# Neighbourhood attention in a fused network: scores and exponentials three pairs ahead, probabilities scaled in place, plain transposes

## The chip, the cores and the metric

The kernel runs on one core of one Trainium2 chip. The metric is device time in microseconds (us) of the whole program; lower is better. The kernel before took 2819.57 us (median of 3 runs, 2819.53 to 2821.28). One core has five engines that run their own instruction queues in order and meet at semaphores: TensorE (PE), VectorE (DVE), ScalarE (ACT), GpSimd (POOL) and SyncE (SP, which only issues transfers here).

## The reference, cut to what matters

The program is a stack of 16 sublayers on 256 tokens of width 1024, all in float32. Layer 1 has the neighbourhood attention, the only sublayer whose computation the change touches. It has 16 heads of 64 values; the 256 tokens are 4 rows of 64 columns, and each token may look at 16 columns around its own, in all 4 rows, with a relative bias:

```python
q, k, v = jnp.split(h @ w_in, 3, axis=-1)
q = _rms_norm(q.reshape(shp), q_norm)
k = _rms_norm(k.reshape(shp), k_norm)
...
s = jnp.einsum('bqhd,brkhd->bhqrk', q_r, k_blk).astype(jnp.float32) * scale
s = jnp.where(col_mask[:, None, :], s + bias, NEG_INF)
p = jax.nn.softmax(s.reshape(B, NA_HEADS, GRID_W, win_r * GRID_W), axis=-1)
return jnp.einsum('bhqrk,brkhd->bqhd', p, v_blk)
```

With 4 rows and a window of 8 rows, every query sees all 256 keys, so each head is a 256x256 softmax with a mask and a bias. After it come the product with `w_out` (1024x1024) and the residual.

## The kernel before, in words

Weights arrive in units of 512 KB in a ring of 6 buffers (SP, line 587). ACT copies each unit to a rounded high part (`high`, line 1484), DVE subtracts to get the low part (`low`, line 2070), and TensorE multiplies with high and low parts, three products for each tile (`three`, lines 724 to 726). Up to 7 units are held split. `splits(n)` on ACT and on DVE issues all units up to tile n at that place of the queue. In the program of an attention sublayer the tiles are numbered 0 to 15: 0 to 7 are queries and keys, 8 to 11 the values, 12 to 15 `w_out`.

The neighbourhood attention (`na` in each engine's program) has these stages. First eight tiles of queries and keys, each normalised by head: TensorE sums the squares (line 1115), DVE and ACT make the inverse root, and DVE writes the normalised tile (line 2526, semaphore `p_out`). Then four value tiles, which TensorE writes to PSUM banks 4 and 5 in turn and ACT saves (line 1833, two copies for each tile, semaphore `p_v`). Then the attention itself over 8 pairs of heads. For each head h:

- TensorE: scores, two products with 256 columns (line 1122). They go to one of four banks (0, 1, 6, 7), so a pair's banks are free for the pair two later once the maxima of the first are out.
- POOL: bias plus column mask, two additions of 128x256 (line 677), into one of two buffers (the bias of head h+2 waits for the maximum of head h).
- DVE: scores times scale plus bias, from PSUM into one of two buffers (line 2531), then the negated maximum by row (line 2499, semaphore `s_max`). Call this pair of instructions `scores(h)`.
- ACT: the exponentials with their sums, two instructions and two reads of the accumulator (line 1767, semaphore `s_exp`), into one of four homes.
- DVE: reciprocal of the sums (line 2480). ACT: identity times the reciprocal, two instructions (`inverse_diagonal`, line 1782).
- TensorE: four products of a 128x128 block of exponentials with such a scaled diagonal (line 1141), which transposes and normalises in one. ACT copies the result to SBUF (`turned`, line 1790).

For each pair TensorE multiplies with the values (line 1154) into bank 4 or 5, and DVE splits the output: a high part (line 2092) and, after it, a low part (line 2094, semaphore `s_saved`). The product with `w_out` starts when 7 pairs are saved.

Another attention (MLA, layer 2) uses the same three functions in another form: there DVE scales the exponentials in place (`inverse_sums`, lines 2482 and 2485) and TensorE uses plain transposes (line 1143).

Before the change the scores of pair 0 stand behind the second value tile and those of pair 1 behind the fourth; ACT issues the exponentials of heads 0 and 1 between the splits of tile 13 and the save of the last value tile. DVE splits tiles 11 and 12 before `scores(0)`, and tile 13 behind `scores(1)`.

Of the kernel before, what the change touches and what calls it, by code (L numbers as in the profile page):

```python
# [13 lines left out]
P = 128  # L14
# [24 lines left out]
NA_ROWS, NA_COLS = 15, 31  # L39
MLA_H, MLA_QK, MLA_NOPE, MLA_ROPE, MLA_V = 16, 96, 64, 32, 64  # L40
# [64 lines left out]
def build(nc, A, out, subs=None):  # L105
# [41 lines left out]
    with ExitStack() as ctx:  # L147
# [27 lines left out]
        inv_diag = junk.rearrange("p (a b n) -> p a b n", a=2, b=TT)  # L175
# [80 lines left out]
        s_inv = sem("s_inv")  # L256
# [31 lines left out]
        at_s, na_b = (xn[:, c, :].rearrange("p (a b t) -> p a b t", a=2, b=TT) for c in range(2))  # L288
        na_e, na_e2 = wc(T), wc(T)
        assert wc.at <= NA_R0  # L290
# [18 lines left out]
        def conv_bias(s, j, gu, f):  # L309

            return col(2 * j + Par.CB + subs[s][1] * 48 + 24 * gu + f)

# [403 lines left out]
        def _(pe):  # L716
# [410 lines left out]
            def softmax_attention(s, q_of, k_of, at_v, at_p, at_pT, early=False):  # L1127
# [3 lines left out]
                def turned(h):  # L1131
# [26 lines left out]

                scores_of_pair(1, q_of, k_of)
                for g in range(1, pairs + 2):  # L1160
                    if early and g + 1 < pairs:
                        pe.wait_ge(s_max, h0 + 2 * g)
                        scores_of_pair(g + 1, q_of, k_of)
                    if g >= 2 and early:
                        values(g - 2)
                    if g <= pairs:
                        turned(2 * g - 2)
                    if g >= 2 and not early:
                        values(g - 2)
                    if not early and g + 1 < pairs:  # L1170
# [5 lines left out]
            def na(s):  # L1176
# [13 lines left out]
                for j in range(4):  # L1190
# [7 lines left out]
                softmax_attention(s, part(na_q), part(na_k), na_v, na_p, na_pT, early=True)  # L1198
                w_out(s, base[s] + 12)

            def mla(s):
# [141 lines left out]
                softmax_attention(s, q_of, k_of, ml_v, ml_p, ml_pT)  # L1343
# [127 lines left out]
        def _(act):  # L1471
# [291 lines left out]
            def softmax_exps(s, src, scale_of, at_p):  # L1763
                def exps(h):
                    act.wait_ge(s_max, heads_before(s) + h + 1)
                    for tt in range(TT):
                        act.activation(at_p[:, h % 4, tt, :], src(h, tt), ACT.Exp, scale=scale_of(h, tt),
# [1150 lines left out]
```

## Time and profile before

| what | value |
|---|---|
| median of 3 runs | 2819.57 us |
| the profiled execution's own time | 2818.18 us |
| its span | 2816.4 us |
| PE busy | 2742.7 us (97%) |
| DVE busy | 2009.7 us (71%) |
| ACT busy | 1570.1 us (56%) |
| POOL busy | 101.1 us (4%) |
| mean share of full TensorE clock | 0.995 |

The 1.8 us between the span and the execution's own time lie around the program. All times of day below are microseconds from the start of the span. The value tiles of the neighbourhood attention run to about 848, its attention from 849.00 to 886.2, where the first product with `w_out` starts. A busy time counts an instruction from its start to its modelled end, and neighbours on one engine overlap a little: the distance from start to start is what one instruction costs its queue. An idle time in square brackets stands before the instruction, with the one that ended it.

### The profile page before, as it was taken

How to read it: one execution, taken by the hardware profiler on the slowest of the kernel's cores; microseconds unless marked ns; L12 is line 12 of the kernel's file. 1: busy time of each engine (PE TensorE's matmuls, PEld its weight loads, DVE VectorE, ACT ScalarE, POOL GpSimd, SP SyncE). 2: the span in 40 equal slices, each digit the busy share in tenths (PEclk: the TensorE clock that was granted, in tenths of full speed). 3: DMA queues.
4: the chain of work that ended last, by engine and by line, in shares of the span. 5: the costliest groups of instructions: out<-in, count | busy, mean ns of one | idle time of the engine just before them, and what ended most of it. 6: DMA issues, size and time to landing. Idle time of an engine off the chain costs nothing.

```text
span 2816.4 us, 41348 instructions
## 1 busy us (share of the span) xinstructions
PE 2742.7 (97%) x16708; PEld 2391.3 (85%) x16708; DVE 2009.7 (71%) x2587; ACT 1570.1 (56%) x2242; POOL 101.1 (4%) x147
## 2 busy tenths in 40 slices
PE   8999989999999999999999999999999999999998
PEld 7889878888897888888888888998788878888887
DVE  6668876676666667667766676688766778867887
ACT  5556555555557555545655455565544756655664
POOL 0000000010012000001100000000000100000000
PEclk9999999999999999999999999999999999999999
DMA  8555446676552655653345566543565456544562
GB/s 260 185 164 164 124 132 195 187 212 192 171 165 76 209 182 187 194 185 102 111 151 185 186 191 191 157 151 113 166 193 177 153 185 203 189 159 140 177 232 93
DMA packets 406258, 478.04 MB, mean 170 GB/s; under 512 B 16634, under 2 KB 332820, under 8 KB 406068
## 3 DMA queue, kind: packets, MB, share of 16 engines
q1 hardware_dynamic: 404244, 469.07, 52.8%
q0 software_dynamic: 1632, 6.25, 0.8%
q8 instruction: 133, 2.18, 0.3%
q14 instruction: 57, 0.47, 0.1%
q10 hardware_dynamic: 192, 0.08, 0.0%
HBM read 474.29 MB, written 1.05 MB: 169 GB/s over the span
## 4 chain that ended last, share of the span: by engine, by line
PE 89%; DVE 6%; ACT 2%; issue 2%; POOL 1%; DMA 0%; ACTq 0%; POOLq 0%; DVEq 0%
PE Wk L733 28%; PE Wk L740 15%; PE Y L724 10%; PE Y L725 10%; PE Y L726 10%; PE Wk L724 4%; PE Wk L726 3%; PE Wk L725 3%; DVE w_lo L2070 2%; PE Y L857 1%; PE Y L1048 1%; PE Y L1154 1%; PE Wk L1141 0%; DVE work L2272 0%; PE Y L1061 0%
## 5 line engine op out<-in xcount | busy, mean ns | idle before, releaser
L2070 DVE TENSOR_TENSOR w_lo<-ring,w_hi 128x1024 fp32r<-128x1024 f32 (+2 forms) x910 | 1062.3, 1197 | 310.7 <-ACT w_hi L1484 309.1
L1484 ACT ACTIVATE w_hi<-ring 128x1024 fp32r<-128x1024 f32 (+1 forms) x894 | 899.8, 1037 | 315.1 <-PE Wk L740 216.2
L733 PE MATMUL Wk<-xT,w_hi 128*128 128x512 f32 x3584 | 904.4, 392 | 3.1 <-DVE xT L2181 1.8
L733 PEld LDWEIGHTS Wk<-xT,w_hi 128*128 128x128 f32 x3584 | 647.7, 189 | 122.1 <-issue 4.9
L740 PEld LDWEIGHTS Wk<-xT,w_lo 128*128 128x128 f32 x3584 | 494.4, 190 | 38.7
L740 PE MATMUL Wk<-xT,w_lo 128*128 128x256 f32 x3584 | 505.9, 282 | 0.0
L724 PE MATMUL Y<-w_hi,hid_hi 128*128 128x512 f32 x936 | 368.6, 394 | 8.0 <-issue 4.1
L725 PE MATMUL Y<-w_lo,hid_hi 128*128 128x512 f32 x936 | 365.9, 391 | 0.0
L726 PE MATMUL Y<-w_hi,hid_lo 128*128 128x512 f32 x936 | 364.9, 390 | 0.0
L1585 ACT ACTIVATE work<-Wk 128x512 f32<-128x512 f32 x224 | 133.1, 594 | 249.6 <-PE Wk L740 249.6
L724 PE MATMUL Wk<-xT,w_hi 128*128 128x256 f32 x736 | 214.9, 292 | 0.9 <-DVE xT L2181 0.9
L724 PEld LDWEIGHTS Y<-w_hi,hid_hi 128*128 128x128 f32 x936 | 177.0, 189 | 43.3 <-DVE hid_lo L2226 4.7
L726 PEld LDWEIGHTS Y<-w_hi,hid_lo 128*128 128x128 f32 x936 | 176.6, 189 | 37.5
L726 PE MATMUL Wk<-xT,w_lo 128*128 128x256 f32 x736 | 208.1, 283 | 0.0
L725 PE MATMUL Wk<-xT,w_hi 128*128 128x256 f32 x736 | 208.0, 283 | 0.0
L725 PEld LDWEIGHTS Y<-w_lo,hid_hi 128*128 128x128 f32 x936 | 177.2, 189 | 32.5
L1591 ACT ACTIVATE hid_hi<-work 128x512 fp32r<-128x512 f32 x112 | 70.8, 632 | 222.9 <-DVE work L2224 121.0
L2226 DVE TENSOR_TENSOR hid_lo<-work,hid_hi 128x512 fp32r<-128x512 f32 x112 | 77.6, 693 | 106.0 <-ACT hid_hi L1591 106.0
L724 PEld LDWEIGHTS Wk<-xT,w_hi 128*128 128x128 f32 x736 | 140.7, 191 | 6.0 <-issue 2.7
L725 PEld LDWEIGHTS Wk<-xT,w_hi 128*128 128x128 f32 x736 | 141.0, 192 | 1.1 <-issue 1.0
L726 PEld LDWEIGHTS Wk<-xT,w_lo 128*128 128x128 f32 x736 | 140.8, 191 | 0.0
L2248 DVE TENSOR_TENSOR work<-Wk,work 128x512 f32<-128x512 f32 x88 | 60.8, 691 | 82.2 <-ACT work L1585 82.2
(315 smaller groups left out, 3123.5 us busy)
## 6 DMA issues: line engine op xcount, KB each, us to landing
ring<-in_ffn_w_gu SPq DMA_DIRECT2D x352, 512.0 KB, 4.5
ring<-in_ffn_w_down SPq DMA_DIRECT2D x224, 512.0 KB, 4.6
ring<-in_ffn_w_up SPq DMA_DIRECT2D x96, 512.0 KB, 5.8
ring<-in_hg_w_in SPq DMA_DIRECT2D x80, 512.0 KB, 3.7
ring<-in_na_w_in SPq DMA_DIRECT2D x24, 512.0 KB, 4.3
ring<-in_hg_w_out SPq DMA_DIRECT2D x16, 512.0 KB, 4.0
ring<-in_lru_w_in SPq DMA_DIRECT2D x16, 512.0 KB, 4.5
ring<-in_kv_w SPq DMA_DIRECT2D x16, 512.0 KB, 5.1
```

Source lines behind the costliest of these rows:

```text
L724: pe.matmul(o, l_hi, r_hi, start=first, stop=False)
L725: pe.matmul(o, l_hi, r_lo, start=False, stop=False)
L726: return pe.matmul(o, l_lo, r_hi, start=False, stop=last)
L733: pe.matmul(o[f], hi[:, c:c + P], xT_both[:, k, :], start=k == 0, stop=False)
L740: mm = pe.matmul(o[f][:, 0:T], lo[:, c:c + P], xT_hi[:, k, :], start=False, stop=k == KD - 1)
L857: mm = pe.transpose(part_bank(tt, n)[:, k * P:(k + 1) * P], x[:, tt, a:a + P], ident)
L1484: act.activation(*both[-1], ACT.Copy).then_inc(hi_done, 1)
L1585: act.activation(o[:, m, :, :], halves_of(m, 1), ACT.Copy).then_inc(rest_saved, 1)
L1591: act.activation(hid_hi[:, h, :], ff_hid[:, h, :], ACT.Copy).then_inc(hidden_high, 1)
L2070: ins = dve.tensor_tensor(l, r, h.bitcast(F32), ALU.subtract)
L2226: dve.tensor_tensor(hid_lo[:, h, :], ff_hid[:, h, :], hid_hi[:, h, :].bitcast(F32), ALU.subtract)\
L2248: step(dve.tensor_tensor(wide(ff_hid[:, h, :]), halves_of(1, 0), ff_rest[:, 1, :, :], ALU.add))
```

## The change

- TensorE's transposes in the neighbourhood attention become plain ones, as in MLA. `inverse_diagonal` on ACT is gone, and DVE scales the exponentials in place with two `tensor_scalar` for each head, as MLA does.
- The exponentials get six homes (`NA_AHEAD`). Exponentials of head h wait for the transposes of head h-6.
- Scores of pair 0 are issued after the first value tile (and wait there for the last normalised key tile, `p_out`), those of pairs 1, 2 and 3 after the second, third and fourth; pairs 2 and 3 wait for the maxima of pairs 0 and 1. In the loop TensorE does, for pair g: transposes of both heads, values of pair g-1, scores of pair g+4.
- ACT does the exponentials of heads 0 and 1, 2 and 3, 4 and 5 ahead of the saves of value tiles 1, 2 and 3 (counted from 0), each behind the splits of one tile. In the loop it copies the transposes of head h and then does the exponentials of head h+6. It also makes the high part of the output now (`high_of`); DVE only the low part (`low_of`).
- DVE's order is: splits up to tile 11, `scores(0)`, and then for h from 1 to 15 `scores(h)`, `inverse(h-1)`, with the splits of tile 12 behind h=1 and of tile 13 behind h=3, and a `low_of` behind h=11, 13 and 15; then `inverse(15)` and the other five `low_of`.
- POOL's program and the transfers are unchanged.

```diff
+NA_AHEAD = 6
...
                         for tt in range(TT):
                             o = bank(2 + h % 2)[:, kk * T + tt * P:kk * T + (tt + 1) * P]
-                            p = at_p[:, h % 4, tt, kk * P:(kk + 1) * P]
-                            if early:
-                                mm = pe.matmul(o, p, inv_diag[:, h % 2, tt, :], start=True, stop=True)
-                            else:
-                                mm = pe.transpose(o, p, ident)
+                            mm = pe.transpose(o, prob(h)[:, tt, kk * P:(kk + 1) * P], ident)
...
+                if early:
+                    for g in range(pairs):
+                        turned(2 * g)
+                        turned(2 * g + 1)
+                        if g:
+                            values(g - 1)
+                        if g + 4 < pairs:
+                            pe.wait_ge(s_max, h0 + 2 * g + 6)
+                            scores_of_pair(g + 4, q_of, k_of)
+                    values(pairs - 1)
+                    return
...
                     v_product(base[s] + 8 + j, bank(4 + j % 2))
-                    if j == 1:
+                    if j == 0:
                         pe.wait_ge(p_out, u0 + 8)
-                        scores_of_pair(0, part(na_q), part(na_k))
+                    elif j >= 2:
+                        pe.wait_ge(s_max, heads_before(s) + 2 * j - 2)
+                    scores_of_pair(j, part(na_q), part(na_k))
                 pe.wait_ge(p_v, v0 + 8)
...
-                def inverse_diagonal(h):
-                    act.wait_ge(s_inv, h + 1)
-                    if h >= 2:
-                        act.wait_ge(s_turned, h0 + h - 1)
-                    for tt in range(TT):
-                        act.activation(inv_diag[:, h % 2, tt, :], ident, ACT.Copy, scale=a_stat(3, h)[:, tt:tt + 1])\
-                            .then_inc(s_prob, 1)
...
+                if high_of is not None:
+                    for g in range(pairs):
+                        for h in (2 * g, 2 * g + 1):
+                            turned(h)
+                            if h + NA_AHEAD < NA_H:
+                                exps(h + NA_AHEAD)
+                        if g:
+                            high_of(g - 1)
+                    high_of(pairs - 1)
+                    return
...
+                def high_of(g):
+                    act.wait_ge(s_out, heads_before(s) + 2 * g + 2)
+                    o = bank(4 + g % 2)[:, 0:T].rearrange("p (a t) -> p a t", a=TT)
+                    act.activation(backwards(xT_hi[:, g:g + 1, :]), o, ACT.Copy).then_inc(s_high, 1)
                 for j in range(4):
                     splits(base[s] + 10 + j)
-                    if j == 3:
-                        exps(0)
-                        exps(1)
+                    if j:
+                        exps(2 * j - 2)
+                        exps(2 * j - 1)
                     act.wait_ge(unit_done, units_to(base[s] + 9 + j))
...
+            def inverse_sums(s, h, p):
+                dve.wait_ge(s_exp, 2 * (heads_before(s) + h + 1))
+                r = a_stat(3, h)
+                step(dve.reciprocal(r, a_stat(2, h)))
+                for tt in range(TT):
+                    dve.tensor_scalar(p[:, tt, :], p[:, tt, :], r[:, tt:tt + 1], None, ALU.mult).then_inc(s_prob, 1)
...
+                def low_of(g):
+                    dve.wait_ge(s_high, saves_before(s) + g + 1)
+                    hi, lo = (backwards(a[:, g:g + 1, :]) for a in (xT_hi, xT_lo))
+                    dve.tensor_tensor(lo, bank(4 + g % 2)[:, 0:T].rearrange("p (a t) -> p a t", a=TT),
+                                      hi.bitcast(F32), ALU.subtract).then_inc(s_saved, 1)
-                splits(base[s] + 12)
+                splits(base[s] + 11)
                 scores(0)
-                scores(1)
-                splits(base[s] + 13)
-                softmax_attention(s, scores, split=TT)
+                for h in range(1, NA_H):
+                    scores(h)
+                    inverse(h - 1)
+                    if h in (1, 3):
+                        splits(base[s] + 12 + h // 2)
+                    if h >= 11 and h % 2:
+                        low_of((h - 11) // 2)
+                inverse(NA_H - 1)
+                for g in range(3, NA_H // 2):
+                    low_of(g)
```

## Rows read from the trace of the kernel before

**Rows 1.** The page's first line.

```profile
span 2816.4 us, 41348 instructions
```

**Rows 2.** The chain of waits from 855.5 to 886.3, shares by line.

```profile
by line: PE Wk L1141 38.9%; PE Y L1154 27.5%; ACT work L1790 9.2%; ACT work L1767 8.2%; PE Y L1122 7.6%; issue 5.5%; PE Wk L1122 3.5%; PE Y L724 1.4%; ACTq L1780 0.1%
```

**Rows 3.** Timeline of PE: start, duration, engine, line, operation, count, idle before.

```profile
835.23 1.13 PE L1122 MATMUL Wk<-work 64*128 64x256 f32 x8
...
849.00 1.14 PE L1122 MATMUL Y<-work 64*128 64x256 f32 x8 [0.93 <-ACT work L1833]
...
865.15 2.29 PE L1141 MATMUL Wk<-junk,work 128*128 128x128 f32 x16
...
869.47 2.29 PE L1141 MATMUL Wk<-junk,work 128*128 128x128 f32 x16
...
885.17 1.08 PE L1154 MATMUL Y<-work 128*64 128x256 f32 x8 [0.69 <-ACT work L1790]
```

**Rows 4.** Timeline of ACT, a value save, one round of a head, last copy.

```profile
835.33 0.84 ACT L1833 ACTIVATE work<-Y,stat 128x256 f32<-128x256 f32 x2 [2.55 <-PE Y L726]
...
859.18 0.58 ACT L1790 ACTIVATE work<-Wk 128x512 f32<-128x512 f32 x1
859.65 0.69 ACT L1782 ACTIVATE junk<-cst,stat 128x128 f32<-128x128 f32 x2
860.24 0.50 ACT L1767 ACTIVATE work<-xn,stat 128x256 f32<-128x256 f32 x1
...
861.22 0.69 ACT L1782 ACTIVATE junk<-cst,stat 128x128 f32<-128x128 f32 x2
...
884.52 0.60 ACT L1790 ACTIVATE work<-Wk 128x512 f32<-128x512 f32 x1 [0.30 <-PE Wk L1141]
```

**Rows 5.** Timeline of DVE, value tiles and one output.

```profile
830.20 0.75 DVE L2526 SCALAR_TENSOR_TENSOR work<-Wk,na_gain,work 128x512 f32<-128x512 f32 x1 [1.36 <-ACT work L1761]
...
837.15 2.36 DVE L2070 TENSOR_TENSOR w_lo<-ring,w_hi 128x1024 fp32r<-128x1024 f32 x2 [2.92 <-ACT w_hi L1484]
839.43 0.68 DVE L2531 SCALAR_TENSOR_TENSOR xn<-Wk,xn 128x512 f32<-128x512 f32 x1
840.14 0.69 DVE L2499 TENSOR_REDUCE stat<-xn 128x2 f32<-128x512 f32 x1
840.75 0.68 DVE L2531 SCALAR_TENSOR_TENSOR xn<-Wk,xn 128x512 f32<-128x512 f32 x1
...
857.35 0.42 DVE L2094 TENSOR_TENSOR xT<-Y,xT 128x256 fp32r<-128x256 f32 x1
857.69 0.68 DVE L2531 SCALAR_TENSOR_TENSOR xn<-Y,xn 128x512 f32<-128x512 f32 x1
```

**Rows 6.** Timeline of PE in the MLA attention, plain transposes of two heads.

```profile
1393.57 1.04 PE L1143 MATMUL Wk<-cst,xn 128*128 128x128 f32 x8
```

**Rows 7.** Timeline of DVE in the MLA attention, scaling in place.

```profile
1386.19 0.16 DVE L2482 RECIPROCAL stat<-stat 128x2 f32<-128x2 f32 x1
1386.38 0.62 DVE L2485 TENSOR_SCALAR xn<-xn,stat 128x256 f32<-128x256 f32 x2
1386.91 0.68 DVE L2664 TENSOR_REDUCE stat<-Wk 128x2 f32<-128x512 f32 x1
```

**Rows 8.** Timeline of POOL, the biases of two heads.

```profile
840.91 2.66 POOL L677 TENSOR_TENSOR xn<-work,cst 128x256 f32<-128x256 f32 x4 [48.59 <-DVE stat L2499]
```

**Rows 9.** Timeline of DVE beside POOL, a split while biases are made.

```profile
787.76 1.73 DVE L2070 TENSOR_TENSOR w_lo<-ring,w_hi 128x1024 fp32r<-128x1024 f32 x1 [0.20 <-ACT w_hi L1484]
```

**Rows 10.** Timeline of POOL in the same stretch, its second bias instruction.

```profile
788.37 1.67 POOL L677 TENSOR_TENSOR xn<-work,cst 128x256 f32<-128x256 f32 x1
```

**Rows 11.** One line's instructions: ns min/median/max, first and last start, shapes.

```profile
L2309 DVE TENSOR_SCALAR work<-work x8: 693/694/697, 218.1 to 1935.9; 128x1024 f32<-128x1024 f32 x8
```

**Rows 12.** Timeline of PE in the MLA sublayer, behind a gap.

```profile
1327.49 1.27 PE L1281 MATMUL Y<-work,cst 64*128 64x512 f32 x3 [2.13 <-DVE work L2593]
```

**Rows 13.** A stretch: us, busy PE PEld DVE ACT POOL, clock, DMA share, GB/s.

```profile
1328.29:1331.70 3.41, 3.41 (x15) 2.94 (x14) 1.88 (x3) 3.38 (x8) 0.00 (x0) 0.50 0.00 0
```

More of the change, by code:

```diff
@@ L288, in build @@
         at_s, na_b = (xn[:, c, :].rearrange("p (a b t) -> p a b t", a=2, b=TT) for c in range(2))
+        na_p2 = work[:, wc.at:wc.at + 2 * TT * T].rearrange("p (a b c) -> p a b c", a=2, b=TT)
+        assert wc.at + 2 * TT * T <= NA_R0
         na_e, na_e2 = wc(T), wc(T)
-        assert wc.at <= NA_R0
         wc = Carve()
@@ L311, in conv_bias, with na_prob @@
             return col(2 * j + Par.CB + subs[s][1] * 48 + 24 * gu + f)
+        def na_prob(h):
+            m = h % NA_AHEAD
+            return na_p[:, m, :, :] if m < 4 else na_p2[:, m - 4, :, :]
         def latents(a, b):
@@ L1157, in values @@
                                 mm.then_inc(s_out, 1)
+                if early:
[9 more added lines that the diff above has]
+                    return
                 scores_of_pair(1, q_of, k_of)
                 for g in range(1, pairs + 2):
[L1161 to L1165, printed above, removed]
                     if g <= pairs:
                         turned(2 * g - 2)
-                    if g >= 2 and not early:
+                    if g >= 2:
                         values(g - 2)
-                    if not early and g + 1 < pairs:
+                    if g + 1 < pairs:
                         pe.wait_ge(s_exp, 2 * (h0 + 2 * g))
@@ L1766, in exps @@
                     for tt in range(TT):
-                        act.activation(at_p[:, h % 4, tt, :], src(h, tt), ACT.Exp, scale=scale_of(h, tt),
+                        act.activation(prob(h)[:, tt, :], src(h, tt), ACT.Exp, scale=scale_of(h, tt),
                                        bias=a_stat(1, h)[:, tt:tt + 1], accum_out=a_stat(2, h)[:, tt:tt + 1])\
@@ L1797, in softmax_attention @@
                         exps(2 * g)
-                    if diagonals:
-                        inverse_diagonal(2 * g - 1)
                     turned(2 * g - 2)
@@ L1803, in softmax_attention @@
                     turned(2 * g - 1)
-                    if g < pairs and diagonals:
-                        inverse_diagonal(2 * g)
             def save_v(o, b, tile, n=1):
@@ L1834, in na @@
                                        ACT.Copy, scale=stat[:, 4 + tt:5 + tt]).then_inc(p_v, 1)
-                softmax_attention(s, exps, na_pT, diagonals=True)
+                softmax_attention(s, exps, na_pT, high_of)
             def mla(s):
@@ L2469, in hgrn, with softmax_attention @@
                 split_pair(HG_PAIRS - 1)
-            def softmax_attention(s, scores, split=1, at_p=None):
-                h0, g0 = heads_before(s), saves_before(s)
-                def inverse_sums(h):
-                    dve.wait_ge(s_exp, 2 * (h0 + h + 1))
-                    r = a_stat(3, h)
-                    if at_p is None:
-                        dve.reciprocal(r, a_stat(2, h)).then_inc(s_inv, 1)
-                        return
-                    step(dve.reciprocal(r, a_stat(2, h)))
-                    for tt in range(TT):
-                        p = at_p[:, h % 4, tt, :]
-                        dve.tensor_scalar(p, p, r[:, tt:tt + 1], None, ALU.mult).then_inc(s_prob, 1)
+            def inverse_sums(s, h, p):
[4 more added lines that the diff above has]
+                    dve.tensor_scalar(p[:, tt, :], p[:, tt, :], r[:, tt:tt + 1], None, ALU.mult).then_inc(s_prob, 1)
+            def softmax_attention(s, scores, prob):
+                h0, g0 = heads_before(s), saves_before(s)
                 for i in range(1, NA_H + 4):
@@ L2490, in softmax_attention @@
                     if i <= NA_H:
-                        inverse_sums(i - 1)
+                        inverse_sums(s, i - 1, prob(i - 1))
                     if i >= 5 and i % 2:
@@ L2494, in softmax_attention @@
                         dve.wait_ge(s_out, h0 + 2 * g + 2)
-                        o = bank(4 + g % 2)[:, 0:T].rearrange("p (a t) -> p a t", a=split)
+                        o = bank(4 + g % 2)[:, 0:T].rearrange("p (a t) -> p a t", a=1)
                         split_out(g, 1, o, (s_high, g0 + g + 1), s_saved)
@@ L2686, in mla @@
                 splits(t0 + 16)
-                softmax_attention(s, scores, at_p=ml_p)
+                softmax_attention(s, scores, lambda h: ml_p[:, h % 4, :, :])
             def lru(s):
```

24 lines of the change are left out of this document (13 added, 11 removed).

## The prediction

> **What bounds the kernel now.** I read the page first, then the chain of waits over the attention, then the timelines of PE, ACT, DVE and POOL from 830 to 890, and for operations that this stage lacks the same engines in the MLA attention. The profiled execution took 2818.18 us: a span of 2816.4 us [rows 1] and 1.8 us around it; the median of the runs is 2819.57, 1.4 more. I work in the execution's clock and add the difference to the median.
>
> The chain over the attention lies on TensorE for 77%: products with the scaled diagonals 38.9%, values 27.5%, scores 11.1% [rows 2]. A pair costs a period of 4.32 us (865.15 to 869.47), of which the diagonal products are 2.2, scores and values a little over 1 each; the attention begins at 849.00 and its last values end at 886.2, where w_out follows at once [rows 3]. So the quantity to forecast is the moment at which w_out can start; what follows is TensorE's own work and should move with it. ACT is close behind: for a head a copy 0.47, two diagonals 0.59, exponentials 0.98 (859.18 to 861.22) [rows 4], 4.1 a pair.
>
> **What is removed and moved.** TensorE: plain transposes of two heads take 1.04 from first start to last end and some 0.39 a head in the queue [rows 6], where a head's diagonals took 1.1: 16 x 0.7 = 11 us less. Scores of two more pairs go under the value tiles: 2.1 us out of the loop and as much into the value stage. ACT loses 16 x 0.59 = 9.4 us and gets 8 high parts at 0.4. After it TensorE needs 2.9 us a pair, ACT 2 x (0.47+0.98) + 0.4 = 3.3.
>
> DVE gets the scaling. By its rows: scores 0.71 and maximum 0.61, 1.31 a head; low part 0.34 (857.35 to 857.69) [rows 5]; reciprocal 0.19 and two scalings 0.53, 0.72 a head [rows 7]. A pair is 2 x 2.03 + 0.34 = 4.4 us. DVE becomes the bound, above the old 4.32, and the gain can come only from heads done earlier.
>
> **The walk, without any collision.** TensorE ended value tile 1 at 835.2 [rows 3]; a tile is 5.8, so tile 0 ends at 829.45. The last `p_out` comes at 830.95 [rows 5], so scores 0 wait 1.5 us there. Tiles 1, 2, 3 end at 837.8, 844.6, 851.5, each followed by 1.06 of scores. DVE: low parts of tile 11 until 834.15, scores 0 and 1 until 836.8, inverse 0. Tile 12's split waits for ACT, which first does exponentials 1 and saves value tile 1 (ended 837.8, save 0.7), so its high part starts at 838.7 and its low part, 1.1 later [rows 5], ends at 842.1. Scores 2, inverse 1, scores 3 (maximum out 845.5), inverse 2. ACT: exponentials 3, save of tile 2, and at 847.2 the high part of tile 13; DVE's low parts of it end at 850.6. From there DVE never rests: 12 x 1.31 + 13 x 0.72 + 3 x 0.34 = 26.1, with 0.4 of small waits, so inverse 15 is out at 877.1.
>
> A stall on the side: the save of value tile 3 is queued on ACT behind exponentials 5, whose maximum comes at 854.1. All of TensorE's loop waits for that save, from 852.5 to 855.9. DVE needs TensorE's next scores (pair 4) only at 858.9, and they are there at 857.9, so the gap is covered, with 1 us to spare at full clock.
>
> The tail: after exponentials 15, ACT still has copies 10 to 15, TensorE values 4 to 7, with high and low parts between. Step by step (copy to values 0.65, from 884.52 [rows 4] to 885.17 [rows 3]; as estimates from the durations, transposes to copy 0.65, values to high part 1.16, high part 0.5, low part 0.45) low part 6 is out 4.9 us after inverse 15: w_out at 882.0 against 886.2, 4.2 us earlier.
>
> Now the order. POOL starts the bias of head h+2 when the maximum of head h is out, 0.77 after that maximum's start (840.14 to 840.91), two additions of 0.66 [rows 5, 8]. DVE goes on with reciprocal (0.60 after the same start) and reaches the first scaling at 0.79 [rows 7]. They meet for every head from 1 to 13. With POOL ahead by 0.03: first scaling waits until 1.32, POOL's second addition gets in at 1.45, the second scaling waits until 2.0, the next instruction starts at 2.27 instead of 1.32: 0.94 lost a head. (At 787.7 POOL was ahead by 0.04, and won.) The bound is from below 0 (no collision) and from above 2 x 0.69 = 1.4 (two whole additions). I take 0.94, since the nearest rows give both the order and the waiting.
>
> The Trainium skill ("SBUF — State Buffer", "Who interferes with whom") says that VectorE's `tensor_scalar` may run in a mode that takes the port pair shared with GpSimd, and that the one that comes second blocks fully. The trace agrees for the two-input case [rows 9, 10]; no row here shows it for `tensor_scalar`.
>
> Ten heads (4 to 13) lie on DVE's unbroken chain and one more (inverse 1, before maximum 3) ahead of tile 13's split: 11 x 0.94 = 10.3 us. TensorE's wait for the last save grows to some 5 us and stays covered, since DVE is later too. w_out would start at 892.3.
>
> **The clock.** At 1327.49 TensorE resumed after 2.13 us of idle time [rows 12], and from 1328.29 the granted clock was 0.50 of full, 1.2 GHz, until 1331.70 [rows 13]. Gaps of that kind will come here: the one before the loop, and in the loop, where DVE takes 6.3 us a pair and TensorE is busy for 2.9 of them. At half clock a pair costs TensorE 5.8, still under 6.3. In the tail it is on the path: values 4 and 5 and the transposes between, 1.8 us more. I count 0.4 of net: half of the tail's 1.8, less 0.5 for the small waits that vanish when DVE is slower. Sum: 892.3 + 0.4 = 892.7, 6.5 later than 886.2. Forecast: 2818.18 + 6.5 = 2824.7 in the execution's clock, 2826.1 against the median.
>
> SP and DMA: the units of tile 13 leave the ring about 5 us later. The ring held still from 855 to 885 before, so this is hidden. Two of six homes lie where `na_e` was last read at 828.8: free.
>
> **Rivals.**
> 1. *DVE gets in first.* If the first scaling takes the port before POOL's first addition, only the second waits: 0.43 a head, 4.7 us in all. 882.0 + 4.7 + 0.9 of clock = 887.6, 1.4 late: 2821.0. For: the lead of 0.03 is small against what a start stamp says. Against: 787.76.
> 2. *No collision (the other side).* The scaling doesn't take what POOL uses, and the walk holds: 882.0, plus 0.9 where half clock after the gap at 852.5 makes pair 4's scores late. 3.3 us gained, 2816.3. It decides from 0.38 us a head: below that the change is no loss. For: no row shows a scaling beside a POOL operation that streams a whole tile. Against: the waits in [rows 9, 10] and the pace in [rows 11].
> 3. *Half clock for the whole loop, with the latencies between TensorE and ACT exposed.* Period 5.8 plus handovers comes out above 6.3: 3 to 4 us over the forecast, 2829.5. For: TensorE busy for less than half of the time. Against: six heads of lead.
>
> The Trainium skill ("TensorE: Matmul & The Clock Gate", "Part 4: PE-mode transpose") says that transposes do not count as activity for the clock. That speaks for rival 3; no row here separates it.
>
> **How the numbers follow.** Forecast 0.50 (2824 to 2828), rival 1 0.19, rival 2 0.22, rival 3 0.06, something else 0.03. A measurement of this kernel tells 0.2%, 5.6 us, from no change: slower means above 2825.2, faster below 2813.9. Of the forecast's 0.50 I put 0.40 above the line; with rival 3 and the rest 0.48 slower. Rival 2 with all its slack kept reaches 2813: 0.06 faster. Same: 0.46. Range: from 2815.8 (rival 2 half inside) to 2828.8.
>
> **What would show it.** In the profile after, scalings of 0.8 to 0.9 us instead of 0.35 and bias additions longer than 0.69 for heads up to 13, and normal ones for heads 14 and 15: the collision. One long scaling a head: rival 1. All at 0.35: rival 2. Further: DVE's rate of 6.3 us a pair; a PE gap before the loop that ends with line 1833's copy; a PE wait of 1.5 us after value tile 0; clock 0.5 in the loop. I am wrong if DVE rests in the loop, if w_out waits on something other than a low part, or if the stages after do not shift rigidly.

## The result, and the profile after

| | kernel before | kernel after |
|---|---|---|
| median of 12 runs | 2819.53 us | 2825.72 us |
| lowest to highest | 2817.77 to 2821.28 | 2823.80 to 2827.74 |
| profiled execution: its own time | 2818.18 | 2827.58 |
| profiled execution: span | 2816.4 | 2825.8 |
| start of the last `p_out` instruction on DVE | 830.20 | 832.13 |
| first product with w_out | 886.18 | 894.30 |
| **stretch between the two** | **55.98** | **62.17** |

The ratio is 1.0022, with a 95% interval of [1.0014, 1.0030]: the change makes the kernel slower by 6.2 us. It was forecast at 2826.1.

The stretch in the last line is the measure for everything that follows. It starts at the last DVE instruction that normalises queries and keys ([rows 5], 830.20), before any edit of the change has acted, and ends where w_out begins. It grew by 62.17 - 55.98 = 6.2 us, as much as the median. The two spans differ by 9.4. Of that 1.9 us lie ahead of the stretch and 1.3 behind it, in code that the change does not touch, and the after profile is of one of its slower executions (2827.58, 1.9 over its median).

The chain of waits over the attention, the answer to [rows 2], shares by line:

```profile
by line: DVE work L2492 23.3%; issue 20.3%; DVE stat L2509 19.4%; DVE xn L2541 17.3%; PE Y L1155 8.1%; PE Wk L1144 5.3%; DVE xT L2553 3.7%; DVE stat L2490 2.4%; PE Y L729 1.3%; ACT xT L1839 1.0%
```

Before, 77% of it was TensorE. Now 66% is DVE, and first among its lines stands the new scaling (L2492). The 20.3% called issue lie mostly on DVE too: the chain has 0.69 us under that name before each long second scaling (at 855.14, for one), while the first one is under way. TensorE is left with 15%, most of it the tail.

The timeline of DVE (start, duration, engine, line, operation, count, idle before), the answer to [rows 5, 7]:

```profile
832.13 0.75 DVE L2536 SCALAR_TENSOR_TENSOR work<-Wk,na_gain,work 128x512 f32<-128x512 f32 x1 [1.36 <-ACT work L1770]
...
854.31 0.69 DVE L2509 TENSOR_REDUCE stat<-xn 128x2 f32<-128x512 f32 x1
854.91 0.15 DVE L2490 RECIPROCAL stat<-stat 128x2 f32<-128x2 f32 x1
855.11 0.81 DVE L2492 TENSOR_SCALAR work<-work,stat 128x256 f32<-128x256 f32 x1
855.83 0.77 DVE L2492 TENSOR_SCALAR work<-work,stat 128x256 f32<-128x256 f32 x1
856.52 0.68 DVE L2541 SCALAR_TENSOR_TENSOR xn<-Wk,xn 128x512 f32<-128x512 f32 x1
...
858.03 1.50 DVE L2492 TENSOR_SCALAR work<-work,stat 128x256 f32<-128x256 f32 x2
...
885.04 0.62 DVE L2492 TENSOR_SCALAR work<-work,stat 128x256 f32<-128x256 f32 x2
...
888.40 0.62 DVE L2492 TENSOR_SCALAR work<-work,stat 128x256 f32<-128x256 f32 x2
```

and that of POOL beside it, the answer to [rows 8]:

```profile
855.08 0.68 POOL L682 TENSOR_TENSOR xn<-work,cst 128x256 f32<-128x256 f32 x1 [5.13 <-DVE stat L2509]
855.72 0.73 POOL L682 TENSOR_TENSOR xn<-work,cst 128x256 f32<-128x256 f32 x1
858.00 1.37 POOL L682 TENSOR_TENSOR xn<-work,cst 128x256 f32<-128x256 f32 x2 [1.55 <-DVE stat L2509]
```

Here the collision can be read off. The maximum at 854.31 releases POOL, which starts at 855.08. DVE reaches its first scaling at 855.11, 0.03 us later, and takes 0.81 us for it. POOL's second addition starts at 855.72, the second scaling at 855.83 and takes 0.77. Behind the maximum of head 14 (885.04), where POOL has no bias left to make, two scalings take 0.62 together. From 855.11 to 858.03 a head costs DVE 2.92 us. In the same form, 1.50 to 1.52 for two, stand thirteen pairs of scalings, behind the maxima of heads 1 to 13: three under the value tiles, ten from 855.11 to 881.78.

The timeline of TensorE, the answer to [rows 3]:

```profile
832.93 1.14 PE L1127 MATMUL Wk<-work 64*128 64x256 f32 x8 [1.46 <-DVE work L2536]
...
859.82 1.75 PE L1144 MATMUL Wk<-cst,work 128*128 128x128 f32 x8 [4.72 <-ACT work L1848]
861.50 2.08 PE L1127 MATMUL Wk<-work 64*128 64x256 f32 x8
...
892.25 1.95 PE L1155 MATMUL Y<-work 128*64 128x256 f32 x16
894.30 0.50 PE L729 MATMUL Y<-w_hi,xT 128*128 128x512 f32 x1
```

TensorE waits 1.46 us for the last `p_out`, then 4.72 before its loop, released by ACT's save of the last value tile (L1848). Behind that gap it runs at 1.2 GHz: eight score products take 2.08 us where they took 1.14. Three stretches with their clock (us, busy PE PEld DVE ACT POOL, clock, DMA share, GB/s), the answer to [rows 13]:

```profile
860.70:864.00 3.30, 3.30 (x17) 2.15 (x16) 3.19 (x8) 2.20 (x7) 1.52 (x3) 0.57 0.01 2
874.00:880.00 6.00, 3.51 (x14) 2.07 (x16) 5.86 (x12) 3.23 (x12) 2.57 (x5) 0.50 0.00 0
881.00:892.00 11.00, 7.28 (x57) 4.95 (x56) 8.61 (x22) 7.58 (x23) 1.38 (x2) 1.00 0.01 1
```

The clock fell twice in the loop: at about 860.1, right behind the gap of 4.72 us, and at about 873.8, within a gap of 2.03. In the tail it was full. DVE was busy for 3.19 of 3.3 and 5.86 of 6 us while the clock was low: it set the pace, not TensorE.

### The profile page after: what moved, and what is told of

Its sections match the earlier page's. It is cut to its first block, busy times and chain, and to the rows that moved or that the text cites. A ratio compares the mean times of both kernels' runs of the same rounds, so it can differ in the third digit from the quotient of the medians.

```text
span 2825.8 us, 41217 instructions
## 1 busy us (share of the span) xinstructions
PE 2744.4 (97%) x16644; PEld 2389.8 (85%) x16644; DVE 2026.9 (72%) x2611; ACT 1564.1 (55%) x2218; POOL 102.1 (4%) x147
## 4 chain that ended last, share of the span: by engine, by line
PE 89%; DVE 6%; ACT 2%; issue 2%; POOL 1%; DMA 0%; ACTq 0%; POOLq 0%; DVEq 0%
PE Wk L738 28%; PE Wk L745 15%; PE Y L729 10%; PE Y L730 10%; PE Y L731 10%; PE Wk L729 4%; PE Wk L731 4%; PE Wk L730 4%; DVE w_lo L2085 2%; PE Y L862 1%; PE Y L1053 1%; DVE work L2287 0%; ACT w_hi L1493 0%; PE Y L1066 0%; PE Y L1155 0%
```

## The experiments

Three sets of kernels were run, each set beside the kernel before on its own chip (medians of before: 2819.26, 2819.47 and 2818.76). A table of all stands at the end of the section.

### Is it the collision? The bias later, and no bias

`bias_later` adds one wait on POOL: the bias of head h waits until the scalings of head h-3 are done.

```diff
                             pool.wait_ge(s_max, heads_before(s) + h - 1)
+                        if h >= 3:
+                            pool.wait_ge(s_prob, 2 * (heads_before(s) + h - 2))
```

> The changed kernel with one more wait on POOL: the bias of head h (from 3 on) also waits for the scaling of head h-3, so that its additions run under the next scores and maximum and not under the scalings. The whole computation is kept. Collision theory (POOL's additions hold up DVE's two scalings by 0.89 us a head): every scaling 0.35 us, DVE 2.03 us a head instead of 2.93, the stretch from the last p_out (start of the last normalising instruction) to the first product with w_out 62.2 - 11 x 0.89 = 52.4 us, the time 2825.7 - 9.8 = 2815.9 us, and the maxima no later. Rival (half clock and the handovers between TensorE and ACT set the pace): the stretch stays within 2 us of 62.2 and the time above 2823. Rival (the added wait makes the bias late, a new wait of DVE): scores wait on POOL, and part of the 9.8 us comes back.

Measured: 2816.56 us, ratio 0.9989 [0.9980, 0.9998]; stretch 52.65. Its DVE timeline, then POOL's:

```profile
855.08 0.62 DVE L2494 TENSOR_SCALAR work<-work,stat 128x256 f32<-128x256 f32 x2
...
857.12 0.62 DVE L2494 TENSOR_SCALAR work<-work,stat 128x256 f32<-128x256 f32 x2
```

```profile
855.84 1.33 POOL L684 TENSOR_TENSOR xn<-work,cst 128x256 f32<-128x256 f32 x2 [0.72 <-DVE work L2494]
```

Same work on both engines, another order: POOL now starts at the end of the scalings and lies beside the scores and the maximum, which do not disturb it (1.33 for two) and are not disturbed. A head costs DVE 2.04 us. The collision's price is 62.17 - 52.65 = 9.5 us, and without it the change is a gain, of 2.7 us.

`no_bias` leaves POOL's work out from head 2 on, and DVE adds the biases of heads 0 and 1 in its place:

```diff
-                    for h in range(NA_H):
+                    for h in range(2):
...
-                    dve.wait_ge(s_biased, 2 * (h + 1))
+                    dve.wait_ge(s_biased, min(2 * (h + 1), 4))
```

> The changed kernel with the bias additions of heads 2 to 15 left out (they use those of heads 0 and 1, so the result is not the reference's). POOL is idle in the attention. Collision theory: as with the later bias, 2815.9 us and 52.4 us from the last p_out to w_out, all scalings 0.35 us. If the scalings stay at 0.8 us without POOL, something else holds them (their place in SBUF or their pointer operand), and the time stays at 2825.7. If this kernel is faster than the one with the later bias by more than 1 us, the later bias has a price of its own.

Measured: 2816.71, ratio 0.9989 [0.9980, 0.9998]; stretch 52.64. POOL's whole bias work has no other cost here than its place: taking it out gives 0.01 us of the stretch more than moving it.

### Who gets in first? The reciprocal left out

`no_reciprocal` scales the attention's exponentials by the sums themselves, so that DVE comes to its first scaling earlier than POOL comes to its addition:

```diff
-                step(dve.reciprocal(r, a_stat(2, h)))
+                if subs[s][0] == "na":
+                    r = a_stat(2, h)
+                else:
+                    step(dve.reciprocal(r, a_stat(2, h)))
```

> The changed kernel with DVE's reciprocal left out in the neighbourhood attention (it scales by the sums, so the result is not the reference's). DVE then reaches its first scaling 0.19 us earlier, 0.16 before POOL's first addition instead of 0.03 behind it. If the two take turns in order of arrival: the first scaling is at 0.35, the second waits for one addition (0.7 to 0.8), 0.43 lost a head instead of 0.89; with 0.19 a head saved the stretch from the last p_out to w_out goes from 62.2 to 54.6 and the time to 2818.2. If the order does not matter (POOL always wins, or DVE is held by both additions), both scalings stay at 0.8 and only 13 x 0.19 = 2.5 us are gained, 2823.2.

Measured: 2818.42, ratio 0.9995 [0.9986, 1.0004]; stretch 54.68. Its DVE timeline, then POOL's:

```profile
855.15 0.35 DVE L2495 TENSOR_SCALAR work<-work,stat 128x256 f32<-128x256 f32 x1
855.41 0.78 DVE L2495 TENSOR_SCALAR work<-work,stat 128x256 f32<-128x256 f32 x1
```

```profile
855.31 0.72 POOL L682 TENSOR_TENSOR xn<-work,cst 128x256 f32<-128x256 f32 x1 [0.86 <-DVE stat L2512]
```

With a lead of 0.16 us instead of a lag of 0.03, the first scaling takes 0.35 us; only the second is held. That is what rival 1 of the prediction needed. Order of arrival decides, instruction by instruction. The period is 2.27 instead of 2.92: 0.20 is the reciprocal's own place (854.91 to 855.11 in the kernel after), 0.46 the wait that is gone.

### The same scaling in a form that is not held

`scale_accum` lets the scaling write a row sum as well, which nobody reads:

```diff
-                    dve.tensor_scalar(p[:, tt, :], p[:, tt, :], r[:, tt:tt + 1], None, ALU.mult)
+                        dve.tensor_scalar(p[:, tt, :], p[:, tt, :], r[:, tt:tt + 1], 0.0, ALU.mult, ALU.add,
+                                          accum_out=stat[:, 60 + tt:61 + tt])
```

> The changed kernel with the two scalings written in the form that also sums its output by row (the sums go to spare columns). The whole computation is kept. If the collision comes from the form that moves two elements at a time, this one, at one element a time, does not wait beside POOL: 0.4 to 0.5 us each at any time, at most 0.3 us a head more than an undisturbed pair, stretch 53 to 57 us, 2817 to 2820.5. If every scaling in SBUF collides with POOL whatever its form, both still wait, 0.8 us or more each, and the time is 2826 or more.

Measured: 2819.83, ratio 1.0002 [0.9993, 1.0011]; stretch 56.03. Its DVE timeline, then POOL's:

```profile
854.68 0.48 DVE L2493 TENSOR_SCALAR_CACHE_REDUCE work<-work,stat 128x256 f32<-128x256 f32 x1
855.09 0.08 DVE L2493 DVE_READ_ACCUMULATOR work<-work,stat 128x1 f32 x1
```

```profile
854.65 1.32 POOL L682 TENSOR_TENSOR xn<-work,cst 128x256 f32<-128x256 f32 x2 [0.99 <-DVE stat L2514]
```

POOL is again 0.03 us ahead, and neither is held: all 32 scalings take 474 to 480 ns, POOL 1.32 for two. A head costs 2.32 us. The form is slower where nothing collides (0.48 against 0.35) and faster where something does (0.48 against 0.8).

### The stall before the loop: the save first

In `save_first` ACT saves the last value tile ahead of exponentials 4 and 5:

```diff
-                    if j:
+                    if j in (1, 2):
                         exps(2 * j - 2)
...
+                exps(4)
+                exps(5)
                 softmax_attention(s, exps, na_pT, high_of)
```

> The changed kernel with ACT saving value tile 3 before the exponentials of heads 4 and 5. Prediction's reading (the 4.7 us gap of TensorE before the loop is covered, DVE sets the end): the gap shrinks to under 1.5 us, the stretch from the last p_out to w_out stays 62.2 within 1 us and the time 2825.7 within 1.5. Rival (the gap is on the path): 4 us or so faster, 2821.5. Theory of the clock: no gap, so no fall of the granted clock right behind it, worth at most 1 us.

Measured: 2825.88, ratio 1.0023 [1.0014, 1.0032]; stretch 62.18. In its TensorE timeline the transposes start 22.9 us behind the start of the last `p_out` (830.50) instead of 27.7, and w_out no earlier:

```profile
853.41 1.09 PE L1144 MATMUL Wk<-cst,work 128*128 128x128 f32 x8
...
892.68 0.50 PE L729 MATMUL Y<-w_hi,xT 128*128 128x512 f32 x1
```

The largest wait of TensorE in the after profile, 4.72 us, costs nothing. It is idle time of an engine that is not the bound: in the kernel after, TensorE is busy for 18.8 of the 28.4 us from 859.8 to 888.2, part of them at half clock, and DVE for 27.5.

### The two halves of the change, each alone

`scale_alone` is the kernel before with scaling in place and plain transposes, in the old order of the work:

```diff
-                            if early:
-                                mm = pe.matmul(o, p, inv_diag[:, h % 2, tt, :], start=True, stop=True)
-                            else:
-                                mm = pe.transpose(o, p, ident)
+                            mm = pe.transpose(o, p, ident)
...
-                softmax_attention(s, exps, na_pT, diagonals=True)
+                softmax_attention(s, exps, na_pT)
...
-                softmax_attention(s, scores, split=TT)
+                softmax_attention(s, scores, split=TT, at_p=na_p)
```

> The kernel before with one part of the change alone: scaling in place on DVE and plain transposes, with the old order of scores and exponentials. Collision theory: the scalings collide there too (12 heads), DVE needs 14 x 1.31 + 16 x 0.72 + 12 x 0.89 + 6 outputs at 0.8 = 45 us from 850.2, so w_out starts 12 us later than in the kernel before: 2831.5 us. So the earlier scores give back some 6 us of that. Rival (the scaling is harmless, the loss comes from the new order): at most 3 us slower than before, 2822.5.

Measured: 2835.92 (4 runs), ratio 1.0054 [1.0040, 1.0068]; stretch 69.44, so 13.5 us more than before. Its DVE timeline and its first product with w_out:

```profile
866.15 1.50 DVE L2482 TENSOR_SCALAR work<-work,stat 128x256 f32<-128x256 f32 x2
...
870.50 0.41 DVE L2089 CAST xT<-Y 128x256 fp32r<-128x256 f32 x1
870.94 0.42 DVE L2091 TENSOR_TENSOR xT<-Y,xT 128x256 fp32r<-128x256 f32 x1
...
872.79 1.50 DVE L2482 TENSOR_SCALAR work<-work,stat 128x256 f32<-128x256 f32 x2
```

```profile
901.62 0.80 PE L724 MATMUL Y<-w_hi,xT 128*128 128x512 f32 x1
902.21 0.63 PE L725 MATMUL Y<-w_lo,xT 128*128 128x512 f32 x1
```

A pair costs DVE 6.64 us, as expected, against TensorE's old 4.32. The median is 4.4 us above what was expected. 1.5 of that is in the stretch. Part of the rest can be seen: w_out itself began at half clock, with a product every 0.43 us instead of 0.23 until about 904.3, which is some 1.3 us (a stretch of its trace, columns as above):

```profile
901.70:904.30 2.60, 2.60 (x6) 2.08 (x7) 2.50 (x4) 0.80 (x1) 0.00 (x0) 0.50 0.00 0
```

The remainder, about 1.6 us, is not explained; in the profiled execution the last `p_out` also comes 2.0 us later than in the kernel before (832.18 against 830.20), in code that is the same. What `scale_alone` lacks is worth 69.44 - 62.17 = 7.3 us within the change. That is the early scores and exponentials together with the six homes and the high parts on ACT, which alone take 0.44 us an output from DVE (870.50 to 870.94), some 2.6 us for the six outputs split before DVE's last head. The two were not timed apart.

`diag_ahead` is the other half: six homes, early pairs and high parts on ACT as in the kernel after, but ACT makes scaled diagonals as before.

```diff
+                if subs[s][0] == "na":
+                    dve.reciprocal(inv_of(h), a_stat(2, h)).then_inc(s_inv, 1)
+                    return
...
                             turned(h)
+                            if h + 2 < NA_H:
+                                inverse_diagonal(h + 2)
```

> The other part of the change alone: six homes and the scores and exponentials of three pairs ahead, but normalising by scaled diagonals on ACT and TensorE as in the kernel before, no scaling on DVE. No collision is possible. ACT then has 4.5 us a pair (exponentials 2.0, diagonals 1.2, copies 1.0, high part 0.4), TensorE 4.3: from 853.5 about 30 us, w_out at 884.5, a stretch of 54 us against 56.0 before, 2817.5 us. If the earlier scores were what costs (the stalls under the value tiles), it is slower than the kernel before, 2823 or more.

Measured: 2820.16, ratio 1.0004 [0.9995, 1.0013]; stretch 56.40. From 855 to 885 of its trace (columns as above):

```profile
855.00:885.00 30.00, 27.13 (x205) 20.63 (x206) 16.25 (x36) 28.62 (x95) 10.82 (x17) 1.00 0.01 2
```

ACT is busy for 28.62 of 30 us and TensorE for 27.13. Early work alone brings nothing, since the loop it leaves is bound by ACT at the old pace (60% of the chain of waits lies on ACT, and a pair takes it 4.35 us against the old 4.32): ACT got the high parts on top of the diagonals. TensorE is at full clock throughout, and still the stretch is 3.75 us longer than that of `bias_later`, where it is not.

### A better order, with and without the collision

`in_order` takes `bias_later` and reorders the value stage: ACT makes the high parts of tile 12 together with those of tile 11 and those of tile 13 one value tile earlier, TensorE makes the scores of pair 3 with those of pair 2, and the biases of heads 3 and 5 wait for the splits beside them.

```diff
-                    elif j >= 2:
-                        pe.wait_ge(s_max, heads_before(s) + 2 * j - 2)
-                    scores_of_pair(j, part(na_q), part(na_k))
+                    if j < 2:
+                        scores_of_pair(j, part(na_q), part(na_k))
+                    elif j == 2:
+                        for g in (2, 3):
+                            pe.wait_ge(s_max, heads_before(s) + 2 * g - 2)
+                            scores_of_pair(g, part(na_q), part(na_k))
...
-                    splits(base[s] + 10 + j)
+                    splits(base[s] + 10 + (0, 2, 3, 3)[j])
...
+                            if h in (3, 5):
+                                pool.wait_ge(lo_done, nth[(base[s] + 12 + h // 4, 1)] + 1)
```

> The whole computation. The changed kernel with the later bias, and with what kept DVE idle under the value tiles put in order: ACT splits tiles 12 and 13 one value tile earlier (before the exponentials that wait for maxima), TensorE issues the scores of pairs 2 and 3 both after the third value tile, and POOL makes the biases of heads 3 and 5 after DVE's splits of tiles 12 and 13. If DVE's total work sets the end: from 834.2 it never rests, 16 x 2.03 + 4.6 of splits + 1.0 of low parts = 38 us, the stretch from the last p_out to w_out is 47.8 us instead of 52.6, the time 2811.5 us (0.28% under the kernel before), and TensorE's gap before the loop is gone. If TensorE's own work (loop of 2.9 us a pair from 852.5) or the handovers of the tail set it, not under 51 us and 2815.

Measured: 2815.77, ratio 0.9988 [0.9979, 0.9997]; stretch 52.01. A miss: 0.6 us below `bias_later`, where some 5 were expected. Its DVE timeline, then TensorE's, then one stretch:

```profile
836.10 0.17 DVE L2497 RECIPROCAL stat<-stat 128x2 f32<-128x2 f32 x1 [0.51 <-ACT work L1783]
...
843.12 0.17 DVE L2497 RECIPROCAL stat<-stat 128x2 f32<-128x2 f32 x1 [0.56 <-ACT work L1783]
...
854.91 0.17 DVE L2497 RECIPROCAL stat<-stat 128x2 f32<-128x2 f32 x1 [1.25 <-ACT work L1783]
```

```profile
873.22 1.97 PE L1159 MATMUL Y<-work 128*64 128x256 f32 x8 [0.81 <-DVE xT L2560]
875.12 1.79 PE L1148 MATMUL Wk<-cst,work 128*128 128x128 f32 x8
876.85 1.08 PE L1159 MATMUL Y<-work 128*64 128x256 f32 x8
...
880.93 0.50 PE L733 MATMUL Y<-w_hi,xT 128*128 128x512 f32 x1
```

```profile
873.00:876.40 3.40, 3.18 (x14) 2.13 (x15) 1.61 (x6) 1.95 (x7) 0.00 (x0) 0.53 0.00 0
```

Two things took the gain. DVE still waited for exponentials: 0.51 us for those of head 0, 0.56 for head 2 and 1.25 for head 6. The last need the home of head 0, whose transposes waited behind the last value save. And once DVE was done earlier, the tail was longer: 7.5 us from the last scaling (873.44) to w_out, since ACT's copies were six heads behind and TensorE was at half clock for part of it (eight value products 1.97 us instead of 1.08).

`short_tail` goes at both: transposes and copy of head 0 ahead of the last value save, and ACT's queue written out so that copies catch up before the last exponentials.

```diff
+                    order = ("c1 e7 c2 c3 e8 h0 e9 c4 c5 e10 h1 c6 c7 e11 h2 c8 c9 e12 h3 c10 c11 e13 c12 h4 e14 c13 e15 "
+                             "h5 c14 c15 h6 h7")
...
+                        if g == 1:
+                            pe.wait_ge(p_v, vs_before(s) + 8)
...
-                pe.wait_ge(p_v, v0 + 8)
```

> The whole computation. The kernel with the later bias and the ordered value stage, and two more moves. TensorE does the transposes of heads 0 and 1 before the last value tile and waits for the last saved value only ahead of the first product with values; ACT's queue is written out so that its copies of transposed heads catch up with the exponentials (two heads behind at the end instead of six), with DVE's low parts one to two heads earlier. Theory (after the collision is gone, the end is set by the tail: 7.4 us from the last scaling to w_out, with TensorE at half clock in it): the tail shrinks to some 3 us, DVE's wait of 1.25 us for the exponentials of head 6 goes, TensorE is not at half clock in the tail, and the stretch from the last p_out to w_out is 47.6 us instead of 52.0; about 2811.5 us, 0.28% under the kernel before. Rival (the tail is bound by DVE's last heads and the copies behind them whatever the order): not under 50.5 us and 2814.

Measured: 2811.15 us (6 runs), ratio 0.9970 [0.9958, 0.9982]; stretch 47.54. It beats both kernels, the one before by 7.6 us. Its DVE timeline, then TensorE's, then one stretch:

```profile
876.33 0.62 DVE L2506 TENSOR_SCALAR work<-work,stat 128x256 f32<-128x256 f32 x2
```

```profile
873.97 1.97 PE L1159 MATMUL Y<-work 128*64 128x256 f32 x8
...
879.70 0.50 PE L733 MATMUL Y<-w_hi,xT 128*128 128x512 f32 x1
```

```profile
873.00:877.00 4.00, 3.68 (x17) 1.90 (x17) 3.40 (x11) 2.71 (x10) 0.00 (x0) 0.60 0.00 0
```

The tail is 3.4 us from the start of the last scalings (876.33), where `in_order` had 7.5. The clock fell all the same (0.60 in 873 to 877), against what was expected, so the gain is that of the order alone. The six runs spread from 2807.77 to 2814.27, and the profile is of the slowest of them. Whether the half clock there can be avoided was not tried.

`in_order_collide` is `in_order` without its waits on POOL, so with the collision back:

```diff
-                        if h >= 3:
-                            if h in (3, 5):
-                                pool.wait_ge(lo_done, nth[(base[s] + 12 + h // 4, 1)] + 1)
-                            pool.wait_ge(s_prob, 2 * (heads_before(s) + h - 2))
```

> The ordered value stage, but with POOL's biases started at the maxima as in the changed kernel. Collision theory: every scaling beside POOL is long again, 0.89 us a head for heads 1 to 13, of which some 2.4 us are covered by DVE's small waits: the stretch from the last p_out to w_out goes from 52.0 to 60 to 62 us, the time to 2824.5. If the collision were covered once DVE has room under the value tiles, it stays at 54 us or less.

Measured: 2823.43, ratio 1.0015 [1.0006, 1.0025]; stretch 59.56, two scalings 1.50 us. The later bias is worth 7.5 us in this order too: the collision is no accident of one schedule.

### All runs

| kernel | runs | median us | ratio [95%] | stretch us | us a head on DVE |
|---|---|---|---|---|---|
| before | 12 | 2819.53 | 1 | 55.98 | |
| after | 12 | 2825.72 | 1.0022 [1.0014, 1.0030] | 62.17 | 2.92 |
| bias_later | 11 | 2816.56 | 0.9989 [0.9980, 0.9998] | 52.65 | 2.04 |
| no_bias | 10 | 2816.71 | 0.9989 [0.9980, 0.9998] | 52.64 | |
| no_reciprocal | 10 | 2818.42 | 0.9995 [0.9986, 1.0004] | 54.68 | 2.27 |
| scale_accum | 10 | 2819.83 | 1.0002 [0.9993, 1.0011] | 56.03 | 2.32 |
| save_first | 10 | 2825.88 | 1.0023 [1.0014, 1.0032] | 62.18 | |
| scale_alone | 4 | 2835.92 | 1.0054 [1.0040, 1.0068] | 69.44 | |
| diag_ahead | 10 | 2820.16 | 1.0004 [0.9995, 1.0013] | 56.40 | |
| in_order | 11 | 2815.77 | 0.9988 [0.9979, 0.9997] | 52.01 | |
| in_order_collide | 10 | 2823.43 | 1.0015 [1.0006, 1.0025] | 59.56 | 2.92 |
| short_tail | 6 | 2811.15 | 0.9970 [0.9958, 0.9982] | 47.54 | |

The ratios are against the runs of the kernel before in the same set. Stretch and median move together. Over `before`, the stretch of `after` is 6.2 longer and its median 6.2; `bias_later` has -3.3 and -2.7, `no_reciprocal` -1.3 and -1.1, `short_tail` -8.4 and -7.6. `scale_alone` is the exception (13.5 and 16.7).

## Why the prediction was right, step by step

- **DVE becomes the bound.** Right. It is never idle between 855 and 888 but for 0.17 us, and the chain of waits lies on it.
- **The walk without collision.** Right, to 0.9 us. Counted from the start of the last `p_out`, it had the last inverse out after 46.9 us and w_out 4.9 later, 51.8 in all. `bias_later` has its last scaling out at 878.31, 47.4 after its 830.95, and w_out 5.3 later: 52.65. The terms that were too small are the tail's, by 0.4, and the stretch ahead of it, by 0.5.
- **The price of the collision, 0.94 a head.** Right in kind and nearly in size: 2.92 - 2.04 = 0.88 us. Both scalings wait, the first 0.46 and the second 0.42 over 0.35.
- **Eleven heads pay.** Counted, thirteen pairs of scalings are long, and ten of them lie on DVE's unbroken chain, as forecast. Measured as a whole, the price is 9.5 us, which is 10.8 heads at 0.88, against 10.3 us forecast. The eleventh head can be seen: DVE comes to the scores of head 4 at 853.59, 21.46 us after the start of the last `p_out`, and in `bias_later` at 851.52, 20.57 after it.
- **Order.** POOL came first by 0.03 us, as worked out from [rows 5, 7, 8]. That this is what separates the forecast from rival 1 is shown by `no_reciprocal`. Had rival 1 held, the kernel would have been near the time before (2821.0 forecast). The forecast rested here on a difference of 0.03 us between rows of two engines, a thin support that held.
- **No collision (rival 2).** Refuted as a description of the change, and its time was right as one of the kernel without collision: 2816.3 forecast, 2816.56 for `bias_later`. That is part luck: its 0.9 us for late scores of pair 4 did not come (DVE took them at 859.90 without a wait), and the walk was too small by as much.
- **The wait of scores 0**: 1.5 forecast, 1.46 measured. **The gap before the loop**: some 5 forecast, 4.72 measured, ended by the value save and covered, which `save_first` shows.
- **The clock.** Half right. It fell in the loop, as said, while DVE set the pace. The 0.4 us were put in the tail, and the tail of the kernel after ran at full clock. In `in_order`, `short_tail` and `scale_alone` half clock did reach the tail. Rival 3 did not come. Whether transposes weigh less than products for the clock was not separated by any run: the tail of the kernel after alternates both, and its clock is 1.00.
- **TensorE's own need.** Too small. [rows 6] was read as 0.39 us a head for the plain transposes; it gives 0.52, and a pair costs TensorE 3.10 us in the kernel after (863.51 to 866.61) and not 2.9. It costs nothing here, but at half clock a pair would take 6.2 us (an estimate, twice 3.10), more than DVE's 5.85 for a pair without an output. So the margin against rival 3 was not there; it did not come because the clock was full again at about 863.5 and 881.
- **The sum.** From the same start w_out was forecast after 62.5 us (892.7 less 830.2) and came after 62.17: the walk was 0.9 too small, the collision 0.8 too large, the clock 0.4 too large. The three nearly cancel: that the total agrees to 0.4 us is luck, that each term is right to 0.9 us is not.
- **One sign was wrong.** The prediction looked for bias additions longer than 0.69 us. Their median is 693 ns; beside the scalings they take 0.68 and 0.73. The holding is one-sided here: DVE loses 0.88 us a head and POOL next to nothing (1.37 us for two against 1.33 in `bias_later`). Its second addition is recorded from 855.72, 0.20 before the recorded end of the first scaling; why it isn't held longer was not tried.
- **The stages after shift rigidly.** Nearly: 1.3 us more from the first product with w_out to the end. Together with the 1.9 us ahead of the stretch this is spread over untouched code, where stretches at lower clock differ (from 20 to 40 us the granted clock was 0.91 in the profile before and 0.83 in the one after). What sets them was not looked into.

The Trainium skill ("SBUF — State Buffer", "Who interferes with whom") says that `tensor_scalar` can take the shared port pair except in the form that writes out its accumulator. This case's trace agrees on both: 0.81 and 0.77 us instead of 0.35 for the plain form beside POOL, 0.474 to 0.480 us for the other. The same section of the Trainium skill says that whoever issues first has the pair for the whole instruction and the other fully blocks. The order agrees (`no_reciprocal`), and the measured wait is shorter than that: the first scaling was 0.46 us late beside a POOL instruction recorded with 0.68. For what part of a recorded duration the pair is held, no run here shows.

## What to carry to other kernels

When work moves to an engine that another can hold up, ask what the other does at that moment, and who starts it. Here a wait that starts POOL at the end of DVE's two scalings, instead of at the maximum just ahead of them, turned a loss of 6.2 us into a gain of 2.7, with the same work on every engine. Where a change both moves work and brings it forward, time each half: neither was a gain alone (+16.7 us, and +0.7, which can't be told from none), and together they pay only once POOL's start is moved (2.7 us), and more once the queues are ordered for the new bound (7.6).

## What the runs showed of the hardware that was not expected

- With POOL ahead by 0.03 us DVE waited, behind every maximum from head 4 to head 13, each time with 1.50 or 1.51 us for two scalings instead of 0.62. With DVE ahead by 0.16 (`no_reciprocal`) its first scaling did not wait. Where between the two it turns was not measured.
- A `tensor_scalar` of 128x256 in fp32 from SBUF to SBUF takes 0.35 us. With a row sum added it takes 0.48, the read of the sum is recorded with 0.08 beside the next one, and POOL's additions beside it run at 1.32 for two.
- A fall of TensorE's clock from full to half while DVE was busy for 5.86 of 6 us left DVE's pace at 2.92 us a head. In the tail of `in_order`, where DVE no longer sets the pace, it lengthened eight value products by 0.9 us (1.97 against 1.08) and eight transposes by 0.7 (1.79 in `in_order` against 1.09 in the kernel after).
